# Weight matrices laid out chunk by chunk, and a later schedule for ten gathered row pairs

**Profiler page.** One profiled execution on the slowest core, in us unless ns is written; L12 is line 12 of the kernel. 1 busy time (PEld: TensorE's weight loads), 2 busy tenths in 40 slices (PEclk: granted clock), 3 DMA queues, 4 the chain that ended last, 5 costly groups with the idle time before them and its releaser, 6 DMA issues.

```text
span 1748.8 us, 18701 instructions
## 1 busy us (share of the span) xinstructions
PE 1652.9 (95%) x6876; PEld 1157.0 (66%) x6876; DVE 1136.4 (65%) x2464; ACT 222.2 (13%) x486; POOL 621.6 (36%) x536
## 2 busy tenths in 40 slices
PE   8999999989999689999999889999999999999996
PEld 7788878977555475788888666666666666343442
DVE  4442167120378759999965998787685686666663
ACT  2201034101121002211102221110010010000000
POOL 2000000000157823544562333665565446554320
PEclk9999999999999898999999999999999999999998
DMA  9615300874389966998996778999999999999993
GB/s 293 198 53 153 101 7 1 256 244 138 116 308 389 394 241 252 326 371 336 385 390 247 208 214 297 409 408 409 410 410 410 410 399 409 410 409 409 403 342 108
DMA packets 211910, 510.53 MB, mean 292 GB/s; under 512 B 14519, under 2 KB 109752, under 8 KB 210500
## 3 DMA queue, kind: packets, MB, share of 16 engines
q0 software_dynamic: 74672, 271.55, 40.5%
q1 hardware_dynamic: 137148, 237.79, 38.2%
HBM read 497.71 MB, written 16.29 MB: 294 GB/s over the span
## 4 chain that ended last, share of the span: by engine, by line
PE 82%; DMA 11%; DVE 6%; issue 1%; ACT 1%; ACTq 0%
PE ps L713 80%; DMA arena<-in_u_cols_dram 4%; DMA arena<-in_w_in_dram 3%; DMA arena<-in_v_tab_dram 3%; DVE arena L1559 1%; PE ps L725 1%; DMA arena<-in_w_o_dram 1%; DVE arena L1563 1%; DVE arena L1640 1%; DVE hotg L1563 1%; DVE arena L1574 1%; DVE arena L1251 0%; DVE arena L1248 0%; ACT arena L1014 0%; DMA arena<-in_mem_dram 0%
## 5 line engine op out<-in xcount | busy, mean ns | idle before, releaser
L713 PE MATMUL ps<-arena 128*128 128x256 f32 (+6 forms) x5752 | 1464.9, 416 | 62.2 <-issue 16.5
L713 PEld LDWEIGHTS ps<-arena 128*128 128x128 f32 (+2 forms) x5752 | 995.8, 188 | 519.9 <-issue 279.4
L675 POOL DMA_INDIRECT arena<-in_u_tab_dram,experts x256 | 319.2, 1247 | 708.2 <-DVE dots L1574 359.2
L1600 DVE SCALAR_TENSOR_TENSOR arena<-arena,coef 128x1024 f32<-128x1024 f32 x240 | 309.2, 1288 | 108.3 <-DMA arena<-in_v_tab_dram,experts 107.5
L1574 DVE CUSTOM_DVE_ANT_0 arena<-arena 128x1024 f32<-128x1024 f32 x256 | 313.0, 1224 | 99.2 <-DMA arena<-in_u_tab_dram,experts 98.8
L687 POOL DMA_INDIRECT arena<-in_v_tab_dram,experts x256 | 292.0, 1141 | 179.3 <-DVE arena L1600 120.1
L1014 ACT ACTIVATE arena<-ps 128x256 f32<-128x256 f32 (+2 forms) x204 | 85.3, 421 | 677.4 <-PE ps L713 642.6
L1014 ACT ACTIVATE arena<-ps,bT 128x128 f32<-128x128 f32 (+2 forms) x68 | 36.6, 538 | 307.0 <-PE ps L713 306.9
L713 PE MATMUL ps<-hT_low,w_high 128*128 128x512 f32 x160 | 63.1, 394 | 0.6 <-DVE hT_low L1300 0.6
L713 PE MATMUL ps<-hT_high,w_high 128*128 128x512 f32 x160 | 63.0, 394 | 0.0
L713 PE MATMUL ps<-hT_high,w_low 128*128 128x512 f32 x160 | 62.9, 393 | 0.0
(11 more groups left out here) (136 smaller groups left out, 699.7 us busy)
## 6 DMA issues: line engine op xcount, KB each, us to landing
arena<-in_u_cols_dram SPq DMA_DIRECT2D x128, 512.0 KB, 6.8
arena<-in_v_tab_dram SPq DMA_DIRECT2D x128, 512.0 KB, 6.8
arena<-in_w_in_dram SPq DMA_DIRECT2D x37, 1024.0 KB, 6.2
arena<-in_w_o_dram SPq DMA_DIRECT2D x8, 1024.0 KB, 8.1
arena<-in_w_pq_dram SPq DMA_DIRECT2D x8, 1024.0 KB, 5.3
gates_kept<-arena SPq DMA_DIRECT2D x16, 512.0 KB, 4.0
arena<-gates_kept SPq DMA_DIRECT2D x8, 1024.0 KB, 10.1
beta_copies<-beta_rows SPq DMA_DIRECT2D x1, 4608.0 KB
```

The source lines that it names most:

```text
L675: nc.gpsimd.indirect_dma_start(out=u_ring[:, n % ROWS, :], out_offset=None, in_=u_tab[0], in_offset=bass.IndirectOffsetOnAxis(ap=experts[: ...
L713: return nc.tensor.matmul(dst, lhsT, rhs, start=start, stop=stop, skip_group_check=True)
L1600: nc.vector.scalar_tensor_tensor(out=y_acc, in0=row, scalar=by, in1=y_acc, op0=ALU.mult, op1=ALU.add).then_inc(v_used, 1)
```

**Starting point.**

| | before |
|---|---|
| median of 3 runs (lowest to highest) | 1750.04 us (1744.37 to 1753.52) |
| profiled execution: time / span | 1750.58 / 1748.8 us |
| TensorE busy | 1652.9 us, 95% of the span |
| VectorE / GpSimd busy | 1136.4 / 621.6 us |
| DMA | 510.53 MB, mean 292 GB/s |
| queue q1 (weights, tables): packets, MB, share of 16 engines | 137148, 237.79, 38.2% |
| queue q0 (row gathers and others): packets, MB, share | 74672, 271.55, 40.5% |
| chain that ended last: PE / DMA / DVE | 82% / 11% / 6% |
| VectorE's longest wait for TensorE before the last sums (line 1705) | 29.4 us |

**Reference program.**

```python
z = h @ w_in + b_in                                  # 1024 -> 6400 columns
y_a = fourier_mix(za) @ w_a                          # three branches
y_b = dilated_attention(qkv) @ w_b
y_c = memory_attention(q, mem @ w_mem_kv) @ w_c
gates = sigmoid(z[..., COL_C_END:])                  # 3 x 1024 columns
merged = gates[0] * y_a + gates[1] * y_b + gates[2] * y_c
h = layer_norm(ALPHA * h + merged @ w_o)
# expert sublayer: per token 8 heads, each the best 16 of 16384 experts
q = h @ w_pq                                         # scores against two sets of 128 keys, top 16
y = sum_k gate_k * gelu(u_tab[e_k] . h) * v_tab[e_k]
out = layer_norm(ALPHA * h + y)
```

**Modification.** On the host, each of the seven streamed weight matrices is rearranged into `[chunk][partition][k][256]`, so that a partition's part of a chunk lies in one contiguous stretch (8 KB for a matrix of 1024 rows) where it was eight stretches of 1 KB. The same bytes go to the same places on the chip. In the schedule of pairs, 40 instead of 44 stand among the second group's branch products; behind its output products there is one pair for each unit up to 50 in all, instead of one for every second unit up to 48. `V_PAIRS[1]` falls by two, from 61 to 59, by its formula. Three of the places at which a top-k step stands in the row of pairs move by one or two.

```diff
-YO_PAIRS, TAIL_PAIRS = 44, 48
+YO_PAIRS, TAIL_PAIRS = 40, 50
...
-TOP_PAIR = {6: 2, 50: 4, 72: 6, 120: 8, 134: 10, 166: 12, 198: 14}
+TOP_PAIR = {6: 2, 51: 4, 74: 6, 122: 8, 134: 10, 166: 12, 198: 14}
...
 def tail_pairs(n):
...
-    return min(TAIL_PAIRS, YO_PAIRS + (n + 1 - YO_UNITS) // 2)
+    return min(TAIL_PAIRS, YO_PAIRS + (n + 1 - YO_UNITS))
...
             def load(i):
...
-                cols = slice(n * CHUNK, (n + 1) * CHUNK)
-                w = {"kv": w_mem_kv, "in": w_in, "a": w_a, "b": w_b, "c": w_c, "o": w_o, "pq": w_pq}[what][0]
-                sp.dma_start(dst[:, 0:w.shape[0] // P, :], w.rearrange("(k p) n -> p k n", p=P)[:, :, cols]
-                             ).then_inc(ring_in[slot], 16)
+                w = {"kv": w_mem_kv, "in": w_in, "a": w_a, "b": w_b, "c": w_c, "o": w_o, "pq": w_pq}[what]
+                sp.dma_start(dst[:, 0:w.shape[2], :], w[n]).then_inc(ring_in[slot], 16)
...
+def by_chunk(w):
+
+    rows, cols = w.shape[1:]
+    return np.ascontiguousarray(w[0].reshape(rows // P, P, cols // CHUNK, CHUNK).transpose(2, 1, 0, 3))
...
+    chunked = {name: by_chunk(given[name]) for name in ("w_in", "w_a", "w_b", "w_c", "w_mem_kv", "w_o", "w_pq")}
+    for name, a in {**given, **chunked, **shape_constants(), "u_cols": u_cols}.items():
```

More of the change, by code:

```diff
@@ L1771 @@
     u_cols = _np.ascontiguousarray(given["u_tab"].reshape(KEYS, KEYS, DK, P).transpose(0, 3, 2, 1))
-    for name, a in {**given, **shape_constants(), "u_cols": u_cols}.items():
+    chunked = {name: by_chunk(given[name]) for name in ("w_in", "w_a", "w_b", "w_c", "w_mem_kv", "w_o", "w_pq")}
+    for name, a in {**given, **chunked, **shape_constants(), "u_cols": u_cols}.items():
         arrays[f"in_{name}_dram"] = a
```

**Outcome.** The edit saved 0.55% of the run time.

| | before | after |
|---|---|---|
| median of 15 runs each (lowest to highest) | 1751.73 us (1743.09 to 1754.53) | 1741.11 us (1735.22 to 1746.33) |
| ratio, 95% interval | | 0.9945 [0.9929, 0.9962] |
| profiled execution: time / span | 1750.58 / 1748.8 us | 1736.69 / 1734.9 us |
| TensorE busy | 1652.9 us | 1648.9 us |
| queue q1: packets, MB | 137148, 237.79 | 78908, 237.79 |

The kernel is faster by 10.6 us of the medians, 0.55% by the ratio. The profiled execution of after is one of its quicker ones, 4.4 us under its median, so the spans lie further apart (13.9 us) than the medians.

A forecast was written before the change was run, and what follows sets the result against it. Where the change acts, TensorE was taken to wait for weights sharing full DMA engines with gathered rows. Terms: 13 + 2 (first group) + 2 (clock) - 2 (later norm) = 15 us, giving 1735 us, range 1720 to 1746.

The forecast's parts named there:

- faster by over 0.5%: Whole kernel: the outcome given chance 0.75, against 0.19 for within 0.5% and 0.06 for slower.
- 13 of the 18.2 idle us come back: Second group's branch products: TensorE idles 18.2 us waiting for weights; fewer pairs and larger pieces return 13 us.
- Four pairs are 11 us of DMA, or 10 us of VectorE: Second group's branch products: four pairs taken out move 4.2 MB, about 11 us of DMA, and 10 us of VectorE.
- Larger pieces let a chunk land sooner: Second group's branch products: larger contiguous weight pieces should land a chunk sooner against the gathers' 4 KB rows; no separate size.
- 2 us in the first group's products: First group's products: 6.5 us idle with the DMA at 0.65; quicker loads may return 2 us.
- 2 us of clock: Output products: the clock, 0.88 there after the long wait, may give back 2 us.
- 6 added pairs, 2 us for a later norm: Behind the output products: six added pairs cost VectorE 15 us and DMA 6.3 MB; 2 us charged for a later norm.
- The end is off the path: Kernel's end: two pairs fewer there gain nothing, since VectorE already waits 29.4 us.
- The rival, ten pairs that put VectorE behind (1755 us): Output products to norm: VectorE lags 15 us with only 10 won before, ending near 1755 us; slower had chance 0.06.

**Why the prediction was right in its way and its range, and too high in its gain.**

The forecast was 1735 us, 15 us faster; measured were 1741.11 us, 10.6 us faster by the medians (ratio 0.9945 [0.9929, 0.9962]). The likeliest outcome was put at "faster by over 0.5%"; 0.55% is that, but the interval reaches down to 0.38%, so its coming out on that side of 0.5% is partly luck.

**Main cause.** Two chains meet at the second group's first output product: TensorE's branch products, which wait for weights, and VectorE's merges of them into the gated sum, with pairs in between (a dot with one gathered row, a weighted addition of another) that wait for gathered rows. The later one sets the start, and both draw on DMA engines that are full (share 1.04 at 393 GB/s from 540 to 584 us before). The layout frees the first chain, the four pairs fewer free the second. Neither half alone moved the time clear of noise: the layout alone took 1750.53 us beside 1750.14 (ratio 1.0002 [0.9985, 1.0019]), the schedule alone 1749.20 (0.9995 [0.9979, 1.0010]). With the layout alone TensorE lost its weight waits and then waited 20.03 us instead of 13.31 for the last merge; with the schedule alone it waited 7.3 us for weights and ended its last branch product at 600.2 us. With both, the start of the output products moved from 605.35 to 595.25 us, and nothing of these 10.1 us was given back behind it: the spans end 13.9 us apart, the medians 10.6. Counted from the first of these branch products, the stage took 166.3 us before, 167.4 with the layout alone, 162.2 with the schedule alone and 157.9 with both, one trace each. With four pairs fewer still it took 151.8 us with the layout (time 1737.14 us beside 1750.14) and 159.9 without (1748.04 beside 1751.16): with the old layout fewer pairs bring 3 us, with the new one 13.

**"13 of the 18.2 idle us come back": the term that was mis-sized.** TensorE's idle time in the stage fell from 18.2 to 10.6 us, so 7.6 came back. The step behind the 13 put all of the idle time, the 20.65 us load of w_o and the 10.66 us after it, down to a wait for weights, and set a gain above the 10 to 11 us that it priced four pairs at, so that faster weights would give some on top. But that chunk had landed at 594.68 us, and the remaining time was VectorE's: its last merge ended at 605.25, 0.1 us before TensorE went on. The weight waits proper were 4.9 us, and these did vanish, but the layout alone did not shorten the stage (166.3 to 167.4 us): its own gain was nothing until the pairs moved. And the two gains do not add; they are two arms of a maximum.

**"Four pairs are 11 us of DMA, or 10 us of VectorE."** Right in size with the new layout: four fewer shortened the stage by 9.4 us (167.4 to 157.9). With the old layout they gave 4.2, for there the weights came to hold the end. Which of the two prices counts was left open; it is mainly the DMA's. In the kernel with the layout alone, with VectorE's work on the pairs of this stage halved and every row still gathered, the wait ahead of the output products was 16.24 us instead of 20.03, and VectorE's waits for rows rose from 28.4 to 55.9 us.

**"Larger pieces let a chunk land sooner."** Right: the median landing of a w_in chunk in this stage went from 15.4 to 8.4 us. What was overlooked is who pays: with the layout alone the gathered rows landed in 9.1 and 10.9 us instead of 7.7.

**"2 us in the first group's products."** Not shown: the profiled execution reached the stage of the second group 1.7 us earlier (437.31 us for 439.01), about half of it won before those products. But three traces with the old layout reached it at 439.01 to 442.54 us and four with the new one at 437.31 to 440.23, which overlap; and the longest weight wait among those products went from 5.34 to 5.09 us only.

**"2 us of clock."** Of that order, with the cause open. In the profiled pair 3.4 us were won between the first output product and the last query product, without a change in TensorE's work: the output products took 43.10 us instead of 43.80, the last eight transposes behind the norm 1.10 instead of 1.97, the 32 matmuls after them 10.56 instead of 12.45. So most of it was won behind the norm, not in the output products where the forecast put it. Only two of seven traces show the shorter times behind the norm, the changed kernel's and the one with four pairs fewer still and the layout; that these are just the two kernels with the layout and fewer pairs is unexplained. The mean granted clock is 0.9840 over 32 runs of the kernel before and 0.9851 over 15 of the changed one, and among runs of one kernel 0.001 more goes with about 1.4 us less (slope over 82 runs of six kernels): by that, an estimate, 1.5 us of the medians' 10.6 go with the clock.

**"6 added pairs, 2 us for a later norm."** Too careful: the norm's first step follows the last output product at once (0.02 us) in both traces, and TensorE's wait for the norm is 6.96 us in both.

**"The end is off the path."** Right: VectorE's longest wait for TensorE there is 36.3 us after, 29.4 before.

**The rival, ten pairs that put VectorE behind (1755 us),** did not come to pass: VectorE was busy 46.33 of the 57 us of the output products and the norm.

**What to carry to other kernels.**

Where two chains meet in one wait, price each to the meeting point and take the later: a change that speeds one alone can measure as next to nothing, and two such changes together as more than the sum of what each gave alone. A wait that the profile calls "issue" has an owner; look on the other engines for what ended a tenth of a microsecond before it. And while the DMA engines are full, moving gathers out of the stage can be worth their bytes, even where another engine seems to do the work, as long as no other chain holds the stage's end: four pairs were worth 9.4 us with the quick weights and 4.2 us with the slow ones.

**What the hardware showed that was not expected.**

While the DMA engines were full, the size of the contiguous pieces decided how two queues shared them. With weights in pieces of 1 KB (11939 packets for 11.98 MB on that queue from 480 to 606 us) against rows of 4 KB, a chunk took 15.4 us; in larger pieces (2304 packets for 12.58 MB) 8.2 to 8.4 us, and the rows' landing rose from 7.7 to 9.1 and 10.9 us, while the sum rose only from 393 to about 411 GB/s (540 to 584 us). That pieces of 1 KB are slower by themselves explains little of it: in the first group's stretch from 326 to 419 us, with no rows gathered, a w_in chunk landed in 6.3 us in pieces of 1 KB and in 5.2 to 5.6 us in larger ones. The Trainium skill, "DMA: Bandwidth & Descriptors", section "Queues, rings and completion order", says that a DMA engine takes the queues that have work in turn and drains a whole packet of one before it switches. These traces agree in direction: while a chunk was under way, the queue whose packets had grown landed it in about half the time, and the other queue's rows came later. Whether what the profile counts as a packet is what the Trainium skill calls one, no run here shows.

TensorE's clock: after about 7 us of idling for the norm, the granted clock was 0.50 from 656 to 664 us of before, the lower level (1.2 GHz of 2.4), and eight transposes took 1.97 us, where eight took 1.04 at 302 us, in the midst of steady work. How soon it rose differed from trace to trace behind the same wait: the next 32 matmuls took 12.40 to 12.82 us in five traces and 10.56 in two. Why is open.
